# Gate-and-up products of an FFN: upper weights against upper and lower activations in one matmul of 512 columns

## The edit

The upper and lower halves of the activations now lie in one tensor, and the upper weights meet both in one matmul of 512 columns: upper products go to the first half of a PSUM bank, lower ones to the second. The product with the lower weights stays at 256 columns. A product has 8 matmuls in place of 12. The two halves of each bank are summed later: the kept copies and the gate's sums are 512 wide; GpSimd adds K5 and K3, folds the halves for the second up half, and then folds the gate's halves ahead of the silu; VectorE reduces the first up half from PSUM and multiplies up and gate at once. The silu stands after the last weight split of its period on ScalarE. Three semaphores are added.

```diff
@@ -103,13 +103,12 @@
         f = sb("f", [P, TT, DM])
 
         with ExitStack() as early:
-            x_raw = [early.enter_context(nc.sbuf_tensor("x_raw0", [P, KT, SEQ], f32))]
-        x_hi = sb("x_hi", [P, KT, SEQ], f32r)
+            x_raw = [early.enter_context(nc.sbuf_tensor(f"x_raw{n}", [P, KT, SEQ], f32)) for n in range(2)]
         with ExitStack() as early:
+            early.enter_context(nc.sbuf_tensor("x_upper", [P, KT, SEQ], f32r))
             w_late_x = early.enter_context(nc.sbuf_tensor("w_late_x", [P, 2, UW], f32r))
-        with ExitStack() as early:
-            x_raw += [early.enter_context(nc.sbuf_tensor("x_raw1", [P, KT, SEQ], f32))]
-        x_lo = sb("x_lo", [P, KT, SEQ], f32r)
+        x_both = sb("x_both", [P, 2, KT, SEQ], f32r)
+        x_hi, x_lo = x_both[:, 0, :, :], x_both[:, 1, :, :]
 
         w_raw = sb("w_raw", [P, 2, UW])
         w_hi = sb("w_hi", [P, SLOTS, UW], f32r)
@@ -127,9 +126,9 @@
         with ExitStack() as own:
             def part_sb(name, shape, dt=f32):
                 return own.enter_context(nc.sbuf_tensor(name, shape, dt))
-            part_sb("act_first", [P, 2, SEQ])
-            t_hi = part_sb("t_hi", [P, 4, KT // 2, SEQ // 2], f32r)
-            t_lo = part_sb("t_lo", [P, 4, KT // 2, SEQ // 2], f32r)
+            g_parts = part_sb("g_parts", [P, 2, SEQ])
+            t_both = part_sb("t_both", [P, 2, 4, KT // 2, SEQ // 2], f32r)
+            t_hi, t_lo = t_both[:, 0, :, :, :], t_both[:, 1, :, :, :]
             w_raw_odd = part_sb("w_raw_odd", [P, 2, UW])
         with ExitStack() as own:
             w_late = [own.enter_context(nc.sbuf_tensor(f"w_late{n}", [P, 2, UW], f32r)) for n in range(LATE)]
@@ -457,10 +459,10 @@
         def moving(n):
 
             if n >= T1:
-                return t_hi[:, n - T1, :, :], t_lo[:, n - T1, :, :]
+                return t_both[:, :, n - T1, :, :]
             blocks = slice(0, KT // 2) if n == B11 else slice(KT // 2, KT)
             tokens = slice(HB, SEQ) if n == B22 else slice(0, HB)
-            return x_hi[:, blocks, tokens], x_lo[:, blocks, tokens]
+            return x_both[:, :, blocks, tokens]
 
         def half_slots(i, first, n):
 
@@ -502,8 +504,16 @@
             u = U[i, "gate_up"] + 2 * PLAIN + 2 * par + n
             return it * 16 + (RAW_COUNT[u] - PLAIN // 2) * 16
 
-        g_both, u_second = tmp[:, 0, :], tmp[:, 1, 0:HB]
-        K1, K2, K5, K3 = (tmp[:, 2 + n // 2, n % 2 * HB:(n % 2 + 1) * HB] for n in range(4))
+        halves_of_g = g_parts[:, :, :].rearrange("p t (a b) -> p t a b", a=2)
+        g_both, g_rest = halves_of_g[:, :, 0, :], halves_of_g[:, :, 1, :]
+        K5, K3, K1, K2 = (tmp[:, n, :] for n in range(4))
+
+        def act_tile(it, par):
+
+            if isinstance(it, int):
+                return act_raw[:, 2 * it + par:2 * it + par + 1, :].rearrange("p o (a b) -> p (o a) b", a=2)
+            return act_raw[:, bass.ds(2 * it + par, 1), :].rearrange("p o (a b) -> p (o a) b", a=2)
+
         SEVENS = [nffn[i] * SEVEN - PLAIN for i in range(NP)]
 
         def three(dst, wh, wl, xh, xl, start, stop):
@@ -765,6 +775,26 @@
                 poly(2)
                 poly(3)
 
+            def ffn(i):
+                s0 = SEVENS[i]
+
+                def up_second(it, par):
+                    pool.wait_ge(kept, pair_count(it, par, 4, 4 * s0 + 4))
+                    nc.gpsimd.tensor_tensor(K5, K5, K3, ALU.add).then_inc(u_add, 1)
+                    pool.wait_ge(u_add, pair_count(it, par, 1, s0 + 1))
+                    k5 = tmp[:, 0:1, :]
+                    nc.gpsimd.tensor_tensor(act_tile(it, par)[:, 1:2, :], k5[:, :, 0:HB], k5[:, :, HB:SEQ], ALU.add)\
+                        .then_inc(u_sum, 1)
+
+                def gate_fold(it, par):
+                    pool.wait_ge(g_sum, pair_count(it, par, 2, 2 * s0 + 4))
+                    nc.gpsimd.tensor_tensor(g_both, g_both, g_rest, ALU.add).then_inc(g_fold, 1)
+
+                with pool.Fori(PLAIN // 2, FT // 2) as it:
+                    for par in range(2):
+                        up_second(it, par)
+                        gate_fold(it, par)
+
             def gla(i):
                 nc.gpsimd.memset(g_t[:, 0, :], 0.0).then_inc(gs["w2_zero"], 1)
                 nc.gpsimd.memset(g_keep[:, :], 1.0).then_inc(gs["keep"], 1)
@@ -781,7 +811,9 @@
             for i in range(NP):
                 if i > 0 and parts[i][0] in ("even", "gla"):
                     pool.wait_ge(h_ready, TT * i)
-                if parts[i][0] == "even":
+                if parts[i][0] == "ffn":
+                    ffn(i)
+                elif parts[i][0] == "even":
                     even(i)
                 elif parts[i][0] == "gla":
                     gla(i)
@@ -965,11 +997,12 @@
                     if n < 2:
                         act.wait_ge(g_sum, pair_count(it, par, 2, 2 * s0 + 1 + n))
                     else:
+                        act.wait_ge(gu_free, n0 + PLAIN + 2)
                         act.wait_ge(u_sum, pair_count(it, par, 1, s0 + 2))
-                    nc.scalar.activation(place, bank(SETS[par][src])[:, 0:HB], ACT.Copy).then_inc(kept, 1)
+                    nc.scalar.activation(place, bank(SETS[par][src]), ACT.Copy).then_inc(kept, 1)
 
                 def pair_silu(it, par):
-                    act.wait_ge(g_sum, pair_count(it, par, 2, 2 * s0 + 4))
+                    act.wait_ge(g_fold, pair_count(it, par, 1, s0 + 1))
                     nc.scalar.activation(g_both, g_both, ACT.Silu).then_inc(silu_ready, 1)
 
                 def period(it, par):
@@ -983,9 +1016,9 @@
                     keep(it, par, K3, 0, 3)
                     act.wait_ge(prod, pair_count(it, par, 5, 5 * s0 + 5))
                     sum_upper(*nxt, 1)
-                    pair_silu(it, par)
                     act.wait_ge(w_free, pair_count(it, par, 2, u0 + 4))
                     last_upper(1 - par)
+                    pair_silu(it, par)
 
                 first = (PLAIN // 2, 0)
                 t_upper(0)
@@ -1693,29 +1726,29 @@
                 def gate_first(it, par):
                     dve.wait_ge(kept, pair_count(it, par, 4, 4 * s0 + 1))
                     dve.wait_ge(w_free, pair_count(it, par, 2, u0 + 3))
-                    nc.vector.tensor_tensor(g_both[:, 0:HB], bank(SETS[par][2])[:, 0:HB], K1, ALU.add).then_inc(g_sum, 1)
+                    dve.wait_ge(gu_free, pair_count(it, par, 1, n0 + 2))
+                    nc.vector.tensor_tensor(g_parts[:, 0, :], bank(SETS[par][2]), K1, ALU.add).then_inc(g_sum, 1)
 
                 def gate_second(it, par):
                     dve.wait_ge(prod, pair_count(it, par, 5, 5 * s0 + 5))
-                    nc.vector.tensor_tensor(g_both[:, HB:SEQ], bank(SETS[par][1])[:, 0:HB], K2, ALU.add)\
-                        .then_inc(g_sum, 1)
-
-                def up_second(it, par):
-                    dve.wait_ge(kept, pair_count(it, par, 4, 4 * s0 + 4))
-                    nc.vector.tensor_tensor(u_second, K3, K5, ALU.add).then_inc(u_sum, 1)
+                    nc.vector.tensor_tensor(g_parts[:, 1, :], bank(SETS[par][1]), K2, ALU.add).then_inc(g_sum, 1)
+
+                def up_first(it, par):
+                    dve.wait_ge(w_free, pair_count(it, par, 2, u0 + 4))
+                    b = SETS[par][0]
+                    nc.vector.tensor_reduce(act_tile(it, par)[:, 0, :], bank(b).rearrange("p (a c) -> p c a", a=2),
+                                            AX.X, ALU.add).then_inc(u_first, 1)
+
+                def pair_product(it, par):
+                    up_first(it, par)
+                    pair_mul(it, par)
 
                 def pair_mul(it, par):
                     dve.wait_ge(silu_ready, pair_count(it, par, 1, n0 + 1))
                     dve.wait_ge(u_sum, pair_count(it, par, 1, s0 + 3))
-                    if isinstance(it, int):
-                        tile = act_raw[:, 2 * it + par:2 * it + par + 1, :]
-                    else:
-                        tile = act_raw[:, bass.ds(2 * it + par, 1), :]
-                    nc.vector.tensor_tensor(tile[:, :, HB:SEQ], tmp[:, 0:1, HB:SEQ], tmp[:, 1:2, 0:HB], ALU.mult)
-                    dve.wait_ge(w_free, pair_count(it, par, 2, u0 + 4))
-                    b = SETS[par][0]
-                    nc.vector.tensor_tensor(tile[:, :, 0:HB], ps[:, b:b + 1, 0:HB], tmp[:, 0:1, 0:HB], ALU.mult)\
-                        .then_inc(gu_free, 1)
+                    dve.wait_ge(u_first, pair_count(it, par, 1, s0 + 1))
+                    tile = act_tile(it, par)
+                    nc.vector.tensor_tensor(tile, tile, g_both, ALU.mult).then_inc(gu_free, 1)
 
                 def period(it, par, front):
                     nxt = (it + par, 1 - par)
@@ -1726,7 +1759,6 @@
                     third_sum(*nxt)
                     plain_lower(*nxt)
                     sum_lower(*nxt, 0)
-                    up_second(it, par)
                     gate_second(it, par)
                     sum_lower(*nxt, 1)
```

(25 more changed lines are left out.)

## The program it belongs to

```python
def swiglu(x, w_gu, w_down):          # x 512 x 1024, w_gu 1024 x 5632, w_down 2816 x 1024
    g, u = jnp.split(x @ w_gu, 2, axis=-1)
    return (jax.nn.silu(g) * u) @ w_down

h = h + 0.5 * rmsnorm(swiglu(rmsnorm(h, g_pre), w_gu, w_down), g_post)
```

## The kernel as it stood

| what | value |
| --- | --- |
| median time, three runs | 2150.84 us |
| profiled execution: time; span | 2148.99 us; 2147.3 us |
| TensorE busy over the span | 2129.5 us (99%) |
| VectorE; ScalarE; GpSimd busy | 75%; 56%; 5% |
| TensorE in the chain that ended last | 93% of the span |
| granted TensorE clock | 1.0 of full speed |
| gate-and-up matmuls of 256 columns (L2411 to L2413) | 6720, mean 283 ns busy each |
| upper part of 128x1024 weights on ScalarE (L956) | mean 1055 ns |
| copy of 128x256 from PSUM on ScalarE (L969) | x320, mean 384 ns |
| VectorE, 100.11 to 110.11 us: idle | 1.05 us and 0.63 us |
| VectorE add or multiply of 128x256; of 128x512 (45 to 140 us) | mean 417 to 419 ns; 680 to 693 ns |

### One profiled run, no edit

One profiled execution on the slowest core, in us unless ns is written; L12 is line 12 of the kernel. 1 busy time (PEld: TensorE's weight loads), 2 busy tenths in 40 slices (PEclk: granted clock), 3 DMA queues, 4 the chain that ended last, 5 costly groups with the idle time before them and its releaser, 6 DMA issues.

```text
span 2147.3 us, 36470 instructions
## 1 busy us (share of the span) xinstructions
PE 2129.5 (99%) x13624; PEld 1916.4 (89%) x13624; DVE 1612.1 (75%) x2299; ACT 1195.5 (56%) x1943; POOL 110.4 (5%) x104
## 2 busy tenths in 40 slices
PE   9999999999999999999999999999999999999998
PEld 8999988775888899998899998898889889999987
DVE  8888886798565688889688889855367566888894
ACT  6555654476564565556465556455456446555562
POOL 0000000576000000000000000000000000000000
PEclk9999999999999999999999999999999999999999
DMA  4333432221352223333413333322323422333332
GB/s 158 107 98 115 139 115 68 79 77 52 137 168 79 79 99 107 98 117 118 157 62 105 107 114 131 127 84 94 104 79 118 157 79 72 105 106 100 129 107 97
DMA packets 74498, 227.80 MB, mean 106 GB/s; under 512 B 8177, under 2 KB 22641, under 8 KB 74402
## 3 DMA queue, kind: packets, MB, share of 16 engines
q1 hardware_dynamic: 69936, 214.98, 30.3%
q10 hardware_dynamic: 4466, 11.53, 1.5%
HBM read 224.39 MB, written 2.10 MB: 105 GB/s over the span
## 4 chain that ended last, share of the span: by engine, by line
PE 93%; DVE 4%; ACT 1%; POOL 1%; issue 1%; DMA 0%; DVEq 0%; POOLq 0%; ACTq 0%
PE ps L2411 13%; PE ps L2413 13%; PE ps L2412 13%; PE ps L2457 7%; PE ps L2458 7%; PE ps L2459 7%; PE ps L511 6%; PE ps L512 6%; PE ps L513 6%; PE ps L2583 4%; PE ps L2584 4%; PE ps L2585 4%; PE ps L2347 1%; DVE e_sc L2071 0%; DVE e_max L2070 0%
## 5 line engine op out<-in xcount | busy, mean ns | idle before, releaser
L2411 PE MATMUL ps<-t_hi,w_hi 128*128 128x256 f32 x1280 | 362.3, 283 | 0.0
L2412 PE MATMUL ps<-t_lo,w_hi 128*128 128x256 f32 x1280 | 362.2, 283 | 0.0
L2413 PE MATMUL ps<-t_hi,w_lo 128*128 128x256 f32 x1280 | 362.2, 283 | 0.0
L449 DVE TENSOR_TENSOR w_lo<-w_raw,w_hi 128x1024 fp32r<-128x1024 f32 x180 | 222.6, 1240 | 172.2 <-ACT w_hi L444 171.5
L444 ACT ACTIVATE w_hi<-w_raw 128x1024 fp32r<-128x1024 f32 x186 | 195.9, 1056 | 169.5 <-DMA w_raw<-in_wstream 117.3
L1684 DVE TENSOR_TENSOR w_lo<-f,w_hi 128x1024 fp32r<-128x1024 f32 x152 | 186.2, 1225 | 123.9 <-ACT w_hi L956 123.9
L2411 PE MATMUL ps<-x_hi,w_hi 128*128 128x256 f32 x960 | 271.7, 283 | 0.0
L2412 PE MATMUL ps<-x_lo,w_hi 128*128 128x256 f32 x960 | 271.7, 283 | 0.0
L2413 PE MATMUL ps<-x_hi,w_lo 128*128 128x256 f32 x960 | 271.7, 283 | 0.0
L511 PE MATMUL ps<-x_hi,w_hi 128*128 128x256 f32 (+1 forms) x736 | 250.3, 340 | 1.9 <-DVE x_lo L1561 1.1
L512 PE MATMUL ps<-x_lo,w_hi 128*128 128x256 f32 (+1 forms) x736 | 245.9, 334 | 0.0
(11 more groups left out here) (390 smaller groups left out, 4642.6 us busy)
## 6 DMA issues: line engine op xcount, KB each, us to landing
w_raw<-in_wstream SPq DMA_DIRECT2D x286, 512.0 KB, 3.5
w_raw_odd<-in_wstream SPq DMA_DIRECT2D x80, 512.0 KB, 3.5
x_raw<-in_wstream SPq DMA_DIRECT2D x28, 512.0 KB, 5.8
gain_bc<-in_wstream SPq DMA_DIRECT2D x8, 512.0 KB, 7.0
tmp<-in_post_gains ACTq DMA_DIRECT2D x8, 512.0 KB, 3.6
gain_bc<-in_gains ACTq DMA_DIRECT2D x7, 512.0 KB, 4.7
h<-in_x SPq DMA_DIRECT2D x4, 512.0 KB, 6.1
c_mem<-in_mem ACTq DMA_DIRECT2D x2, 1024.0 KB, 5.4
```

The costliest lines, as they stand in the source:

```text
L449: nc.vector.tensor_tensor(wl, raw(v), wh.bitcast(f32), ALU.subtract).then_inc(w_ready, 1)
L2411: nc.tensor.matmul(dst, wh[:, at], xh[:, b, :], start=first, stop=False, skip_group_check=True)
L2412: nc.tensor.matmul(dst, wh[:, at], xl[:, b, :], start=False, stop=False, skip_group_check=True)
L2413: last = nc.tensor.matmul(dst, wl[:, at], xh[:, b, :], start=False, stop=final, skip_group_check=True)
```

## Expected

The loop through ScalarE and GpSimd, not TensorE's 9.72 us, was to bound gate-and-up: terms of 9.8 us, less overlap plus handovers 9.9 us a period, a gain of 0.18 x 80 = 14 us, so 2137 us (2119 to 2175).

## On the chip

Run time went up by 7.8%.

The changed kernel takes 2318.85 us (median of 4 runs, 2313.26 to 2324.78) against 2150.74 us before: ratio 1.0782, interval 1.0769 to 1.0795. The profiled execution took 2313.26 us with a span of 2311.5 us. The first fence is from its page: part 1, busy time by engine, and part 4, the chain that ended last.

What follows compares the result with a forecast made beforehand.

Steps and rivals of the forecast that it cites:

- The loop: Gate-and-up, through ScalarE and GpSimd around the third product: an estimated 9.9 us a period, setting the period instead of TensorE.
- The term that failed: GpSimd's added work in gate-and-up: two adds of 1.29 us and one of half that size, about 0.7 us.
- TensorE's gain: Gate-and-up matmuls: 360 ns become 347 ns, saving 0.36 us a period, 29 us over 80 periods if TensorE bounds.
- VectorE's slack: VectorE in gate-and-up: about 0.8 us more a period should fit in 1.68 us of idle time.
- its rival: GpSimd's two wide adds in gate-and-up at 1.73 us each: 10.8 us a period, about 2205 us; chance of slower 0.26.

## Review

### Why the prediction was wrong

**The main cause.** GpSimd's three new operations of a period wait for VectorE's operations with two SBUF inputs, and they stand in the loop that releases TensorE's third product (K3 copy, GpSimd, silu, K1 copy, third product). So a period of gate-and-up takes 11.77 us in place of 10.08 us, and the kernel 2318.85 us in place of 2150.74 us. Over 80 periods these 1.69 us make 135 us; some 19 us more lie in gate-and-up, in periods at a lower TensorE clock and at the ends of the stages, and 10 us in the down stages. With nothing changed but the place of one VectorE operand (PSUM instead of SBUF, same sizes and waits, lower weights then wrong numbers) GpSimd's operations fell from 1.85, 1.50 and 1.73 us to 1.30, 0.74 and 1.29 us, the period to 10.00 us and the kernel to 2164.56 us: 154.3 of the 168.1 us.

**The loop was foreseen.** The prediction added up two products, three 512-wide copies, one upper part, the silu and GpSimd's three operations, and said that this loop and not TensorE would set the period. The trace of the changed kernel shows that loop, in that order, with 76 stops in 80 periods, and ScalarE's terms came as read: copies of 0.58 to 0.60 us, a silu of 0.63 us.

**The term that failed.** The prediction gave GpSimd two adds of 1.29 us and one of half the size, 0.7 us: 3.3 us. They took 5.24 us with their gaps (118.52 to 123.76 us), 1.9 us more, which is about what separates the predicted loop of 9.9 us from the measured 11.77. The 1.29 us had been read in a mixer, where VectorE at that moment had at most one SBUF tensor as input; a second row of the mixer, of 2.15 us, which the prediction took as a mere chance, was one where VectorE subtracted two SBUF tensors. In gate-and-up VectorE forms the lower weights in that way, and the added operations fall on these subtractions in each period. The size of a GpSimd operation says little without what VectorE does meanwhile.

**How the two stop each other.** Whichever came first went through at its usual pace, and the other was drawn out until then: GpSimd's 512-wide add that began at 118.52 us ended at 120.37, 1.22 us after VectorE had left its subtraction (by 119.15); VectorE's 512-column subtraction begun inside GpSimd's half-size fold took 1.23 us, not 0.68. Operations of VectorE with a PSUM operand kept 0.68 and 0.69 us. This is as the Trainium skill has it (SBUF — State Buffer, "Who interferes with whom"): a VectorE instruction with two SBUF inputs contends with a GpSimd instruction that reads SBUF, and the later one blocks until the first is done. The trace agrees, to within 0.1 us at each of the three operations.

**TensorE's gain was too large.** The prediction took 227 + 120 = 347 ns for a 512-column and a 256-column matmul, by the steps of two stages that do not mix them. Mixed, the steps have means of 235 and 117 ns, 352 ns together, so TensorE alone would need 9.86 us a period and not 9.72; over 80 periods that is 18 us to be won at most, in place of 29.

**Little gain was left for the loop either.** With GpSimd at its short times the period was 10.00 us, where the prediction had 9.9 for the loop and the kernel before 10.08: 6 us over 80 periods in place of 14. GpSimd's gap of 0.20 us between its first two operations and the first 512-column matmul of the third product (0.34 us to the next start, not 0.235) were not in the sum. And the down stages, on which the prediction put nothing, took 466.3 us in that run against 452.2 us before, which is more than the 6 us.

**VectorE's slack was judged on VectorE alone.** The prediction said that 0.8 us more a period would fit in its idle time. In the changed kernel it did, since everything waited for GpSimd. But that slack could not carry a remedy: with the silu moved behind the next K1 copy the kernel took 2258.52 us, and with the gate's fold put on VectorE 2227.06 us, in both with VectorE busy about 178 of 180 us and subtractions of 2.3 us in place of 1.2 us. With all of GpSimd's new work on VectorE it took 2235.92 us, 83 us less than with GpSimd's help.

**The side on which it ended.** The prediction named this end as its rival, GpSimd's wide adds nearer 2.15 us, put 2205 us on it and gave slower a chance of 0.26. The direction was that of the rival, but its price was too low: it took 1.73 us for each wide add, where they took 1.85 and 1.78 us on average, and left out that the half-size operation is held up by the same wait (1.54 us on average, not 0.7). So it came to 10.8 us a period, and 11.77 was measured.

**What stays open.** The 10 us of the growth of the span outside gate-and-up lie in the down stages (461.9 us against 452.2), where TensorE waits 7.1 us for lower weights from VectorE and did not before. The two engines in each other's way are not the whole reason: with GpSimd's new work on VectorE the down stages still took 462.6 us. What makes VectorE late there was not tried by itself.

### What to carry to other kernels

Before GpSimd is given elementwise work, look at what VectorE runs in the same microseconds: beside subtractions of two SBUF tensors a 512-wide add took 1.7 to 1.9 us and not 1.3, and VectorE lost as well. Where one of VectorE's operands came from PSUM, the two ran side by side without loss (a 512-wide add of GpSimd 1.29 us, VectorE's subtraction of 1024 columns 1.22 us). And add up the loop from copy to copy before counting matmuls: 0.22 us a period saved on TensorE is nothing when the loop around it grows by 1.7 us.

### What the runs showed of the hardware

TensorE's stops cost more than their own length in some periods. In the changed kernel the granted clock had a mean of 0.97 to 0.99 in the four gate-and-up stages (1.00 before). After a stop of 2.15 us at 821 us the matmuls fell to the lower level, 1.2 of 2.4 GHz, as the timeline shows:

```profile
823.55 0.50 PE L2441 MATMUL ps<-t_both,w_hi 128*128 128x512 f32 x1 [2.15 <-ACT tmp L1002]
...
824.42 0.63 PE L2441 MATMUL ps<-t_both,w_hi 128*128 128x512 f32 x1
824.85 0.41 PE L2443 MATMUL ps<-t_both,w_lo 128*128 128x256 f32 x1
825.07 0.63 PE L2441 MATMUL ps<-t_both,w_hi 128*128 128x512 f32 x1
```

The pair then takes 0.65 us in place of 0.35. A view by windows (us, busy of PE, PEld, DVE, ACT and POOL, granted clock, DMA share, GB/s) has 0.72 for that stretch and 1.00 for the next:

```profile
823.00:829.00 6.00, 5.45 (x22) 4.71 (x23) 5.35 (x7) 2.76 (x6) 0.00 (x0) 0.72 0.27 87
829.00:837.00 8.00, 6.24 (x37) 5.26 (x36) 5.26 (x6) 4.32 (x7) 5.07 (x3) 1.00 0.37 113
```

There are ten stretches at the lower level in the four stages. In most periods a stop of 1.6 to 1.7 us left the clock as it was. By the starts of the silu, six periods with such a stretch took 12.7 to 13.4 us where the others beside them took 11.7 to 11.9 us. The second and later stages took 240.0 to 242.2 us, where 20 periods of 11.77 us would be 235.4 us.
